# Attention heads rested by one step, splits put behind a step, and first loads reordered, in a two-block transformer kernel

### Which function is being tuned?

```python
def first_block(x, mem, positions, ...):
    h = x
    for l in range(2):
        hn = rms_norm(h, attn_norm_g[l])
        # hybrid_mixer: hn @ w_in[l] gives, per head family, queries, keys, values and a gate
        #   moba: 6 heads of 64, rotary, causal softmax (one block of 256 keys)
        #   diff: 4 heads, two 32-wide softmaxes subtracted with weight lambda, rms norm per head
        #   sb:   6 heads of 64, stick-breaking weights
        #   y = concat(heads) * silu(gate);  y @ w_out[l]
        h = h + hybrid_mixer(hn, ...)
        # 4 heads of 128 over 256 memory rows
        h = h + memory_cross_attention(rms_norm(h, xattn_norm_g[l]), rms_norm(mem, mem_norm_g[l]),
                                       w_xq[l], w_xkv[l], w_xo[l])
    return rms_norm(h, final_norm_g)

def second_block(x, meta_tokens, ...):
    h = concatenate([meta_tokens, x])                      # 272 rows
    for layer in range(2):
        h = h + 0.5 * swiglu(rms_norm_2(h, ffn1_norm[layer]), ...)   # 1024 -> 2 x 2816 -> 1024
        hn = rms_norm_2(h, mix_norm[layer])
        y = even_mixer(hn, ...) if layer == 0 else odd_mixer(hn, ...)
        h = h + y
        h = h + 0.5 * swiglu(rms_norm_2(h, ffn2_norm[layer]), ...)
    return h[:, 16:]

def odd_mixer(h, w_in, ...):
    cq, ck, cv, dx = split_cols(h @ w_in, ODD_SIZES)
    yc = swa_sinks(norm(cq), norm(ck), cv)                 # windowed attention, 8 heads, 2 key heads
    yd = pool_mixer(dx, d_mix, d_scale)                    # four groups, running means of 2, 4, 8, 16 rows
    return concatenate([yc, yd]) @ w_out
```

### What does the change do?

In block one the moba, diff and stick units and the cross-attention heads get one round of rest once their operands are planned, and a moba unit yields once more between its weighing and its transposes. A merge first waits until a buffer of the ring `whole` is free, then plans its product, yields, and only then plans the split. Behind the last memory chunk three rounds pass before the memory's norm is planned. The table of constants is loaded behind two more weight slabs, and the memory and the meta rows behind the four slabs that the first conversions call for; the squares of the first norm are planned behind two further conversions. In the odd mixer the four pooling groups are worked in the reverse order, and the output projection takes its chunks in another order.

```diff
@@ -316,7 +316,7 @@
         slabs_plan(ins["ev_out"], range(8), 1536, 3)
         ffn_plan("ffn2", 0)
         ffn_plan("ffn1", 1)
-        tiles_plan(ins["od_in"], [4, 0, 5, 1, 2, 3, 6, 7, 8, 9], D)
+        tiles_plan(ins["od_in"], [4, 0, 5, 1, 2, 3, 9, 8, 7, 6], D)
         tiles_plan(ins["od_out"], range(8), D)
         ffn_plan("ffn2", 1)
 
@@ -947,11 +947,9 @@
             x_loaded = load_halves(h, "x_t", META, SEQ, between=fetch)
             fetch()
             pos_loaded = load(pos_i, ins["positions"].to_broadcast([P, SEQ]), "pos")
-            load(consts[:, :], ins["consts"], "setup")
             for _ in range(NRAW - 2):
                 fetch()
-            mem_loaded = load_halves(mem_t, "mem_t", 0, SEQ)
-            meta_loaded = load(h[:, :, 0:META], ins["meta_t"].rearrange("p (c t) -> p c t", c=KC), "meta")
+            load(consts[:, :], ins["consts"], "setup")
             h_ready = list(x_loaded)
 
             def feed_memory(l, loaded, done):
@@ -964,6 +962,9 @@
                         yield True
                 done += [("fed", counts["fed"]), ("square", counts["square"])]
                 if l == 0:
+                    mem_norm.add_last()
+                    for _ in range(3):
+                        yield True
                     later.append(lambda: finish(mem_norm, QB))
 
             for l in range(DEPTH):
@@ -990,13 +991,15 @@
                 angles[name] = st.angle, st.size, st.marks[-1]
 
             rope_angle("32", "angle_g")
-            for k in range(KC):
-                norm.square(h[:, k, C0:TOK], [x_loaded[k]])
             for _ in range(NPART - 2):
                 convert()
                 settle()
+            for k in range(KC):
+                norm.square(h[:, k, C0:TOK], [x_loaded[k]])
             later.append(lambda: finish(norm, QB))
 
+            mem_loaded = load_halves(mem_t, "mem_t", 0, SEQ)
+            meta_loaded = load(h[:, :, 0:META], ins["meta_t"].rearrange("p (c t) -> p c t", c=KC), "meta")
             add("joint_gain", dst=joint_gain[:, 0:KC], a=cols[:, COLUMNS["final"]:COLUMNS["final"] + KC],
                 b=cols[:, COLUMNS["f1g0"]:COLUMNS["f1g0"] + KC], done=sig("joint_gain"))
             cs64 = (rope["cos64"][:, :], rope["sin64"][:, :], [])
@@ -1125,13 +1129,16 @@
                 merged, order = [], []
 
                 def merge(t, mixed_marks=mixed_marks, r_gate=r_gate, merged=merged, order=order, other=other):
+                    while not whole.open():
+                        yield True
                     order.append(t)
+                    last = len(order) > 5
                     s, y, free = whole.take()
                     st = add("merge", y=y[:, 0:N], a=mix[:, t, :], b=gate[:, t, :],
                              ready=flat(list(mixed_marks[t]), r_gate[t], free), done=sig("merged"))
-                    split(y[:, 0:N], st.done, other, t, C0, N, s, urgent=len(order) > 5)
                     merged.append(st.done)
                     yield True
+                    split(y[:, 0:N], st.done, other, t, C0, N, s, urgent=last)
 
                 d0, s0 = MOBA_T, MOBA_T + DIFF_T
                 turn_to = lambda d, t, r, cs, sw: turned_tile(norm, d[:, t, :], r, cs, sw, C0, N)
@@ -1156,10 +1163,10 @@
                 if l == 0:
                     rope_angle("64", "angle_v")
 
-                moba = [[when(lambda t=t: len(r_mqk) >= 2 * t + 2 and r_mv, lambda t=t: moba_unit(t))] for t in range(MOBA_T)]
-                diff = [[when(lambda t=t: len(r_dqk) >= 2 * t + 2 and r_dv, diff_unit(hd)) for hd in (2 * t, 2 * t + 1)]
+                moba = [[when(lambda t=t: len(r_mqk) >= 2 * t + 2 and r_mv, lambda t=t: moba_unit(t), 1)] for t in range(MOBA_T)]
+                diff = [[when(lambda t=t: len(r_dqk) >= 2 * t + 2 and r_dv, diff_unit(hd), 1) for hd in (2 * t, 2 * t + 1)]
                         + [when(lambda t=t: len(mixed_marks[d0 + t]) == 2, diff_norm(t))] for t in range(DIFF_T)]
-                breaking = [[when(lambda t=t: len(r_sqk) >= 2 * t + 2 and r_sv, lambda t=t: stick_unit(t))] for t in range(SB_T)]
+                breaking = [[when(lambda t=t: len(r_sqk) >= 2 * t + 2 and r_sv, lambda t=t: stick_unit(t), 1)] for t in range(SB_T)]
                 units = (breaking[0] + breaking[1] + moba[0] + [feed_memory(l, mem_loaded, mem_fed)] + moba[1] + diff[0] + moba[2]
                          + diff[1] + breaking[2])
                 need = lambda t: [1, 3, 1][(t >= d0) + (t >= s0)]
@@ -1202,7 +1209,7 @@
                                   [tu.done, r_xv], x, hd)
                     probs_t.free[s] = [mx.mixed]
 
-                weave([when(lambda hd=hd: len(r_q) > hd, cross_unit(hd)) for hd in range(X_H)],
+                weave([when(lambda hd=hd: len(r_q) > hd, cross_unit(hd), 1) for hd in range(X_H)],
                       chain(queries, rows_on(mem_norm, xv, r_xv, 512, 0, QB, xm)), active=4, rate=2)
                 norm = Norm(C0, N)
                 together = (5, list(range(X_H)), 3)
@@ -1532,8 +1539,8 @@
                                      [r_c[j], r_ck], r_cv, ycs, j, [col("sinks", j), col("sinks", 4 + j)])
 
                 weave([when(lambda j=j: len(r_c) > j and r_ck, lambda j=j: window_unit(j), 1) for j in range(4)],
-                      chain(run_on(tiles, x, 2, (0, TOK)), run([pool_tile(g) for g in range(4)], x)), active=4, rate=1)
-                add_to_h(Joined(ycs, yds), KC, META, SEQ, 1.0, following, feeds, together=(2, [0, 1, 4, 5, 6, 2, 7, 3], 6))
+                      chain(run_on(tiles, x, 2, (0, TOK)), run([pool_tile(g) for g in (3, 2, 1, 0)], x)), active=4, rate=1)
+                add_to_h(Joined(ycs, yds), KC, META, SEQ, 1.0, following, feeds, together=(2, [0, 1, 7, 6, 2, 5, 4, 3], 6))
 
         for_mix0, for_ffn20, for_ffn11, for_mix1, for_ffn21 = (Norm(*c) for c in 4 * [(0, TOK)] + [(META, SEQ)])
         ffn(xa, joint, 0, TOK, for_mix0, ("mixg0", xa), "ffn10", [lambda k=k: final_norm(k) for k in range(KC)])
```

### What did one profiled run look like?

The page is one execution under the profiler, slowest core; times in us unless marked ns, Lnnn a source line. Parts: engine busy times, 40 slices in busy tenths (PEclk is TensorE's granted clock), DMA queues, the critical chain, the costliest instruction groups (busy, mean ns, idle before and its releaser), DMA issues.

```text
span 1575.5 us, 29061 instructions
## 1 busy us (share of the span) xinstructions
PE 1508.4 (96%) x11699; PEld 1444.5 (92%) x11699; DVE 995.9 (63%) x1741; ACT 812.8 (52%) x1455; POOL 305.7 (19%) x299
## 2 busy tenths in 40 slices
PE   7889998989999999999999999999999999899999
PEld 6778978878989999988888999999999997799999
DVE  6866756776757655568555665555565556776653
ACT  6656645556555444436555554444544445564442
POOL 3633101423201211011222121200121100122200
PEclk9999999999999999999999999999999999999999
DMA  7423634333535555553332555555555553265554
GB/s 248 130 94 100 202 125 138 124 104 120 189 108 168 173 180 163 175 195 127 119 121 88 178 177 174 174 165 184 175 174 176 168 189 123 81 196 184 185 183 137
DMA packets 72645, 244.69 MB, mean 155 GB/s; under 512 B 8896, under 2 KB 12224, under 8 KB 72512
## 3 DMA queue, kind: packets, MB, share of 16 engines
q1 hardware_dynamic: 72512, 242.84, 47.6%
HBM read 241.76 MB, written 1.05 MB: 154 GB/s over the span
## 4 chain that ended last, share of the span: by engine, by line
PE 67%; DVE 5%; ACT 3%; issue 1%; POOL 0%; DVEq 0%; ACTq 0%
PE bank L1576 21%; PE bank L1577 21%; PE bank L1581 21%; DVE w_lo L1893 1%; ACT w_hi L1729 1%; PE bank L1645 1%; PE bank L1717 1%; ACT prob L1798 1%; DVE prob L1884 1%; PE bank L1634 0%; PE bank L1607 0%; PE bank L1603 0%; PE bank L1639 0%; PE bank L1709 0%; DVE prob L1976 0%
## 5 line engine op out<-in xcount | busy, mean ns | idle before, releaser
L1893 DVE TENSOR_TENSOR w_lo<-w_raw,w_hi 128x1024 fp32r<-128x1024 f32 (+2 forms) x463 | 584.4, 1271 | 64.0 <-ACT w_hi L1729 62.7
L1576 PE MATMUL bank<-xa_hi,w_hi 128*128 128x272 f32 (+1 forms) x2136 | 552.3, 292 | 9.8 <-ACT w_hi L1729 9.3
L1729 ACT ACTIVATE w_hi<-w_raw 128x1024 fp32r<-128x1024 f32 (+2 forms) x463 | 469.6, 1020 | 157.7 <-PE bank L1581 133.6
L1577 PE MATMUL bank<-xa_lo,w_hi 128*128 128x272 f32 (+1 forms) x2136 | 541.3, 287 | 0.0
L1576 PEld LDWEIGHTS bank<-xa_hi,w_hi 128*128 128x128 f32 x2136 | 403.9, 189 | 19.1 <-ACT w_hi L1729 9.5
L1577 PEld LDWEIGHTS bank<-xa_lo,w_hi 128*128 128x128 f32 x2136 | 404.6, 189 | 1.0
L1581 PE MATMUL bank<-xa_hi,w_lo 128*128 128x272 f32 (+1 forms) x2136 | 310.9, 286 | 0.0
L1581 PEld LDWEIGHTS bank<-xa_hi,w_lo 128*128 128x128 f32 x2136 | 282.4, 188 | 0.0
L2119 POOL TENSOR_TENSOR ffn_lo<-whole,ffn_hi 128x272 fp32r<-128x272 f32 (+1 forms) x84 | 102.4, 1220 | 444.1 <-ACT ffn_hi L1729 444.1
L1577 PE MATMUL bank<-ffn_lo,w_hi 128*128 128x272 f32 (+1 forms) x704 | 177.8, 286 | 0.0
L1576 PE MATMUL bank<-ffn_hi,w_hi 128*128 128x272 f32 (+1 forms) x704 | 177.8, 286 | 0.0
(11 more groups left out here) (325 smaller groups left out, 1858.7 us busy)
## 6 DMA issues: line engine op xcount, KB each, us to landing
w_raw<-in_ffn_in SPq DMA_DIRECT2D x176, 512.0 KB, 3.6
w_raw<-in_ffn_out SPq DMA_DIRECT2D x64, 512.0 KB, 3.6
w_raw<-in_w_in SPq DMA_DIRECT2D x48, 512.0 KB, 3.6
w_raw<-in_ev_in SPq DMA_DIRECT2D x41, 512.0 KB, 3.5
w_raw<-in_ffn_out SPq DMA_DIRECT2D x32, 384.0 KB, 4.0
w_raw<-in_w_out SPq DMA_DIRECT2D x16, 512.0 KB, 4.1
w_raw<-in_od_in SPq DMA_DIRECT2D x10, 512.0 KB, 4.1
w_raw<-in_w_xk SPq DMA_DIRECT2D x8, 512.0 KB, 3.5
```

What stands on the lines that cost most here:

```text
L1576: eng.matmul(st.o, st.wh[:, c], a_hi, start=st.first and j == 0, stop=False)
L1577: eng.matmul(st.o, st.wh[:, c], a_lo, start=False, stop=False)
L1729: return eng.activation(o, i, ACT.Copy)
L1893: eng.tensor_tensor(st.dst, st.src, st.hi.bitcast(F32), ALU.subtract).then_inc(S["lo"], 1)
```

### How fast was the old version?

| | |
|---|---|
| time, median of 3 runs | 1578.97 us (1576.36 to 1583.58) |
| profiled execution | 1577.31 us, its span 1575.5 us |
| TensorE (PE) busy | 1508.4 us, 96% of the span |
| VectorE (DVE) busy | 995.9 us, 63% |
| ScalarE (ACT) busy | 812.8 us, 52% |
| GpSimd (POOL) busy | 305.7 us, 19% |
| mean granted clock of TensorE | 0.991 |

### What happened to the run time?

The edit saved 1.7% of the run time.

The kernel after takes 1553.18 us (median of 4 runs, 1549.81 to 1555.02) against 1578.96 us: a ratio of 0.9831, 95% interval 0.9803 to 0.986, that is 26.7 us less (22.1 to 31.1 us). The ratio is that of the means over all these runs; the medians alone differ by 25.8 us. The profiled executions' spans are 1575.5 and 1551.9 us. Forecast were 1564 us and 15 us less.

What follows compares the result with a forecast made beforehand. TensorE, busy 96% of the span, was taken as the bound, so only its some 67 us of idle time could move. Terms summed to 23 us; less a third, the forecast was 1564 us, range 1553 to 1577 us.

Steps and rivals of the forecast that it cites:

- The sum of 23 us: Whole kernel: TensorE waits to be removed, 16.2 us on keys and queries, 2 weighed probabilities, 2.9 memory norm, 2 pooling.
- The share given back: A third taken off the 23 us for other waits on banks, probability buffers or at the end of a stage.
- The term of 2 us: First-block heads: the second rest takes perhaps a third of the 6.2 us on weighed probabilities.
- The memory norm's rounds: First block: three rests before the memory norm take the 2.9 us wait on its sum.
- The pooling groups: Odd mixer: the group with one addition comes last instead of that with four, taking 2 of 3.2 us.
- Splits and loads, counted as nothing: Later splits free ScalarE from standing behind a merge; reordered loads act where TensorE hardly waits; both counted as nothing.
- The strongest way to a slower time: Output projections, both layers: delayed heads leave TensorE idle some 10 us each, giving 1584 us; slower by over 0.5%: 0.11.

### Why the direction was right and the size too small

**The main cause.** The prediction said that attention heads' products stand in TensorE's order before their operands are finished, and that a round of rest fills that time with a slab of dense products (24 products; the one at 62.04 us in the kernel before takes 2.9 us, where 2.7 had been reckoned). That is the main cause of the 26.7 us. Adding only the rests to the kernel before gave 15.0 us (ratio 0.9905, 0.9888 to 0.9922); adding the memory norm's rounds as well gave 25.1 us (0.9841, 0.9825 to 0.9858), as good as the whole change (0.9831, 0.9803 to 0.986). The whole change without the rests gave 8.7 us, and its trace kept 17.1 us of waits on the rotated keys and the queries.

**The sum of 23 us.** This is the step that failed: the waits to be removed were added up to 23 us, a third of it was given back, and 15 us were left. The share given back was about right; the sum was too small. In the first block the waits fell by 8.1 us on moba_k, 5.2 us on moba_q, 2.6 of 2.9 us on diff_k and 2.9 us on the memory's sum, as forecast, and beside them by 1.4 us on sb_k, 1.0 us on moba_k's own eviction and 2.2 us on converted weights, which had not been counted, and by 6.2 of 7.2 us on weighed probabilities, of which 2 us had been counted. Together that is 29.6 us. Given back were 8.6 us on the copied transposes (1.9 to 10.5 us), 1.2 us on rstd and 1.1 us on raw_qk, together 10.9 us, or 37%. The balance is 18.7 us; the block's idle time fell by 19.2 us. TensorE's busy time, which had been taken as fixed, fell by 4.4 us more.

**The weighed probabilities were other heads' than assumed.** The term of 2 us was for the second yield of a moba unit, as a third of a row of 6.2 us. But all seven waits of that row stand before the transposes of diff heads, whose unit has no such yield; the moba heads' own came to 1.0 us in the first block (line L1884). Before, the two heads of a diff pair had their scores one right behind the other, and then their transposes, so that VectorE had to weigh both in the same round:

```profile
117.75 1.06 PE L1634 MATMUL bank<-diff_k,diff_q 32*128 32x128 f32 x16 [0.63 <-POOL diff_k L2131]
...
127.11 0.55 PE L1639 MATMUL bank<-consts,prob 128*128 128x128 f32 x3 [0.59 <-DVE prob L1888]
...
128.75 0.55 PE L1639 MATMUL bank<-consts,prob 128*128 128x128 f32 x3 [1.09 <-DVE prob L1888]
```

In the kernel after, the moba heads' transposes stand between the scores of the pair, and each diff head is weighed by itself:

```profile
110.89 0.92 PE L1641 MATMUL bank<-diff_k,diff_q 32*128 32x128 f32 x8
...
114.67 0.82 PE L1646 MATMUL bank<-consts,prob 128*128 128x128 f32 x6
115.42 0.92 PE L1641 MATMUL bank<-diff_k,diff_q 32*128 32x128 f32 x8
...
120.97 0.55 PE L1646 MATMUL bank<-consts,prob 128*128 128x128 f32 x3
```

Of the 6.2 us 1.0 us is left. The kernel's planning gives a reason: there are five probability buffers, a moba unit holds two of them one round longer by its second yield, and a diff head needs two free, so the second head of the pair has to wait its turn. No run has the second yield by itself, so its share of the time stays open.

**The memory norm's rounds.** They were put at their own wait, 2.9 us. With the rests in place that wait was 4.8 us, and the rounds took 4.9 us of idle time. Without the rests they hardly counted: the idle time of the change less its rests was only 1.7 us under the kernel before. The trace shows where the 2.9 us went: the diff heads that follow the sum, which had 0.8 us of waits at their scores and transposes behind it, now had 3.7 us. That the wait grew to 4.8 us because TensorE was no longer held up ahead of it is argued from these numbers and was not isolated.

**The clock, counted as nothing.** Of 23.6 us of span 4.4 us are TensorE's busy time for the same products. The mean granted clock rose from 0.991 to 0.994; with 1.2 and 2.4 GHz the two levels, that is some 28 and some 19 us at the lower one. The timed runs show it too: 24 further runs of the kernel before, timed beside the experiments, were granted 0.988 to 0.993, 0.990 in the mean, and the four runs of the kernel after 0.992 to 0.996, 0.994 in the mean. By these means some 6 us of the 26.7 us come with the clock (an estimate: 0.0037 of 1575 us). Part of this belongs to the change, as the next paragraph shows. Part of it came where nothing had been planned anew: the middle of the second block is 1.6 us shorter with 10.3 us idle in both kernels. There the kernel before has a stretch at the lower clock, and the kernel after has none. Before, then after:

```profile
855.00:870.00 15.00, 12.76 (x82) 12.06 (x82) 4.46 (x6) 7.23 (x16) 4.21 (x6) 0.89 0.27 73
```

```profile
834.00:849.00 15.00, 12.29 (x85) 11.44 (x86) 5.20 (x7) 8.81 (x21) 4.54 (x6) 1.00 0.17 54
```

The two stretches are the same part of the work, 82 and 85 products. This part is not the change's to keep: of the eight kernels profiled, two had that lower stretch, and the kernel with the cross heads' rest alone ran the same list of steps as the kernel before up to 100 us and was granted 0.83 against 0.91 from 60 to 100 us. The Trainium skill, "TensorE: Matmul & The Clock Gate", section "Part 1: The HAM clock gate", has the same two levels and calls the gate's windows free-running, so that runs of one kernel differ in how many products are slow; the 0.988 to 0.993 granted to runs of the kernel before agree.

**The pooling groups.** Taking the largest group first was to bring 2 of the 3.2 us that TensorE waits for pooled rows. The wait did fall from 3.2 to 1.2 us, but in the same stage the waits on weighed probabilities rose from 1.1 to 2.6 us and on the copied transposes from 1.4 to 1.9 us. The odd mixer's idle time is 7.0 us before and 6.9 us after. Yet the mixer is 3.0 us shorter, by the clock. In all five profiled kernels with the old order TensorE waits 2.5 us for the last group's rows and is then granted a lower clock for some ten us; in all three with the new order neither is there. Ten us from that group's product on, before and then after:

```profile
1357.00:1367.00 10.00, 10.00 (x56) 7.94 (x57) 3.42 (x5) 1.75 (x3) 0.72 (x1) 0.66 0.33 105
```

```profile
1336.40:1346.40 10.00, 10.00 (x81) 8.97 (x82) 5.03 (x8) 3.57 (x7) 0.74 (x1) 1.00 0.34 107
```

TensorE is busy throughout in both, with 56 against 81 products. From the mixer's longest wait on a sum of squares (1321.65 us before) to the end of the span the five kernels take 252.7 to 253.9 us and the three 249.7 to 250.9 us. So this term was worth 3 us and not 2, and by another way than the one forecast. The new order of the output projection's chunks came with it and was not tried by itself.

**Splits and loads, counted as nothing.** The later splits alone took 6.2 us off the time (0.9961, 0.9945 to 0.9978), but 2.2 us off the idle time in the profile. What they add on top of rests and memory rounds, with the loads and the pooling order, is 26.7 against 25.1 us with overlapping intervals: nothing that these runs can tell. The waits on converted weights that they remove are gone with the rests alone as well. The order of the loads was not tried by itself; in the three kernels that have it the wait on the first norm's rstd near 29 us is 2.2 to 3.3 us, in the five others 1.0 us.

**The strongest way to a slower time** was that delayed heads would leave TensorE idle at the end of the mixers. That did not come: TensorE has no wait from 132 to 214 us and from 350 to 433 us, where the mixers' output projections lie. What came is smaller and stands earlier: one wait of 4.8 us near 125 us and one of 4.9 us near 345 us on a diff head's copied transposes, against 10 us a layer feared. The kernel after, over the first of them:

```profile
125.00:130.00 5.00, 0.78 (x2) 0.52 (x3) 4.90 (x12) 3.14 (x8) 3.59 (x4) 0.83 0.06 7
130.00:135.00 5.00, 4.74 (x19) 3.86 (x17) 3.32 (x6) 2.82 (x7) 1.28 (x3) 0.50 0.51 161
```

TensorE works 0.78 of 5 us while VectorE works 4.90, and then has half its clock for 5 us. VectorE and ScalarE stand in order there too: the copy came up only at 128.68 us, behind the stick unit's steps and a gate:

```profile
122.70 0.93 ACT L1826 ACTIVATE stick<-stick 128x384 f32<-128x384 f32 x2
...
124.08 0.56 DVE L2029 TENSOR_TENSOR stick<-stick 128x384 f32<-128x384 f32 x1 [0.52 <-ACT stick L1829]
...
127.09 1.68 DVE L1900 TENSOR_TENSOR w_lo<-w_raw,w_hi 128x1024 fp32r<-128x1024 f32 x1
...
128.10 0.42 ACT L1785 ACTIVATE gate<-gate 128x256 f32<-128x256 f32 x1
...
128.68 0.48 ACT L1736 ACTIVATE prob_t<-bank 128x384 f32<-128x384 f32 x1
...
129.22 1.54 PE L1652 MATMUL bank<-prob_t,diff_v 128*64 128x256 f32 x4 [4.84 <-ACT prob_t L1736]
```

The rest of the stick units is what put them there. The kernel after without that one rest took 1550.32 us (ratio to the kernel before 0.9809, 0.9794 to 0.9824), its longest wait at that place was 1.7 us, and its idle time 46.3 us against 47.9 us; its busy time was 3.5 us less as well.

### What carries over to other kernels?

Where every engine works through a fixed list, short waits of the bottleneck engine for one operand are removed by moving that product back by one piece of dense work that is at least as long as the longest such wait; list all the waits of this kind, the small ones and those on a second step too, before the gain is summed. Do not size a wait that stands behind others by its length in the old trace: it may grow once they are gone, and removing it may only pass its time on to the waits behind it. Look up which head a waiting row belongs to before an edit to one kind of head is credited with it. Rest only the units whose wait shows, for a rest without need (the stick units' 1.4 us) can move work onto a round that is full.

### What did the runs show of the hardware that had not been expected?

TensorE's granted clock moves a kernel of this kind by several us without any change of its work. Over the eight profiled kernels the mean lay between 0.989 and 0.997, and busy time for the same 11699 products between 1508.5 and 1500.5 us. The same 40 us of the same list of steps held 256 products in one execution and 231 in another. The 24 runs of the kernel before went from 1576.05 us at 0.993 to 1584.51 us at 0.988.

Some of it follows the waits. In the three kernels that have them, each of the six waits of 4.8 to 5.8 us on copied transposes is followed by a stretch in which the granted clock of a slice of 5 us falls to between 0.50 and 0.64, and the wait of 2.5 us on pooled rows is followed by such a stretch in five kernels of five. A wait of 2.2 us on a sum in the middle of the second block (861.45 us in the kernel before) goes with one in two kernels of eight. So a wait can cost more than its own length, and idle time in the trace does not show all that a change did: the pooling order left the idle time as it was and took 3.0 us. For changes of under half a per cent, look at idle time and at busy time with its clock, stage by stage, and take the timed ratio for what a user gets.
